# Feed-forward blocks multiplied by Strassen's scheme, and compression as a two tap filter

**Profile.** One profiled execution on the slowest core, in us unless ns is written; L12 is line 12 of the kernel. 1 busy time (PEld: TensorE's weight loads), 2 busy tenths in 40 slices (PEclk: granted clock), 3 DMA queues, 4 the chain that ended last, 5 costly groups with the idle time before them and its releaser, 6 DMA issues.

```text
span 1478.2 us, 23538 instructions
## 1 busy us (share of the span) xinstructions
PE 1395.5 (94%) x8962; PEld 1124.7 (76%) x8962; DVE 358.5 (24%) x931; ACT 307.9 (21%) x811; POOL 159.1 (11%) x268
## 2 busy tenths in 40 slices
PE   7999988999999999999989998899999999999995
PEld 4677766777769977777977777677776798777785
DVE  1222132335413311000222222423442241110003
ACT  1112242243310311000121223423431021110003
POOL 2100425000000000000301123320000010000000
PEclk9999999999999999999999999899999999999997
DMA  9997535596653766566956655457757547556640
GB/s 281 258 249 200 182 98 132 157 314 218 213 196 142 229 213 238 182 215 201 243 156 185 178 153 161 129 168 256 239 182 236 202 135 263 187 184 234 204 157 33
DMA packets 212771, 288.37 MB, mean 195 GB/s; under 512 B 14186, under 2 KB 201788, under 8 KB 211388
## 3 DMA queue, kind: packets, MB, share of 16 engines
q1 hardware_dynamic: 193573, 190.25, 42.5%
q10 hardware_dynamic: 9047, 71.53, 13.0%
q0 software_dynamic: 10048, 25.19, 6.4%
HBM read 277.03 MB, written 72.49 MB: 236 GB/s over the span
## 4 chain that ended last, share of the span: by engine, by line
PE 85%; DMA 5%; DVE 4%; SPq 2%; issue 2%; ACT 2%; ACTq 0%; DVEq 0%
PE psum L1645 77%; PE psum L1649 8%; DMA toep_scratch<-arena 3%; DMA w_ring<-in_w_in 1%; DMA yT<-in_cache_nsa_kv 1%; DMA w<-in_cmp_w 1%; SPq L577 1%; DVE pt L1502 0%; SPq L552 0%; SPq L532 0%; DVE logit L1393 0%; ACT xT L1212 0%; DVE logit L1558 0%; DVE arena L1601 0%; DVE logit L1374 0%
## 5 line engine op out<-in xcount | busy, mean ns | idle before, releaser
L1645 PE MATMUL psum<-arena,w_ring 128*128 128x144 f32 (+3 forms) x3584 | 679.5, 352 | 4.0 <-DVE arena L1622 2.3
L1645 PEld LDWEIGHTS psum<-arena,w_ring 128*128 128x128 f32 x3584 | 577.5, 190 | 106.7 <-issue 6.5
L1645 PE MATMUL psum<-xT,w_ring 128*128 128x288 f32 (+1 forms) x1472 | 362.4, 399 | 6.8 <-DMA w_ring<-in_w_in 3.8
L1645 PEld LDWEIGHTS psum<-xT,w_ring 128*128 128x128 f32 x1472 | 264.4, 190 | 80.8 <-issue 10.5
L1622 DVE TENSOR_TENSOR arena<-arena 128x288 f32 x64 | 29.3, 458 | 195.9 <-ACT arena L1224 195.9
L1224 ACT ACTIVATE arena<-psum 128x288 f32<-128x288 f32 x64 | 26.3, 412 | 193.3 <-PE psum L1645 193.3
L1649 PE MATMUL psum<-ident,regrouped 128*128 128x128 f32 x364 | 56.9, 288 | 2.5 <-ACT regrouped L944 1.8
L891 POOL TENSOR_TENSOR arena<-arena 128x144 f32<-128x144 f32 x24 | 11.7, 489 | 441.0 <-DVE arena L1617 439.9
L1649 PEld LDWEIGHTS psum<-ident,regrouped 128*128 128x128 f32 x364 | 45.1, 149 | 8.0 <-issue 3.3
L1626 DVE SCALAR_TENSOR_TENSOR arena<-arena,psum 128x288 f32<-128x288 f32 x12 | 4.9, 451 | 183.7 <-PE psum L1645 183.7
L1305 DVE COPY arena<-psum 128x512 f32<-128x512 f32 x58 | 39.9, 690 | 33.4 <-PE psum L1649 31.8
(11 more groups left out here) (252 smaller groups left out, 1151.7 us busy)
## 6 DMA issues: line engine op xcount, KB each, us to landing
w_ring<-in_w_ff SPq DMA_DIRECT2D x64, 1024.0 KB, 5.4
w_ring<-in_w_in SPq DMA_DIRECT2D x44, 1024.0 KB, 7.0
out<-in_cache_dil_w ACTq DMA_DIRECT2D x8, 1984.0 KB
w_ring<-in_w_o SPq DMA_DIRECT2D x8, 1024.0 KB, 7.5
out<-in_cache_nsa_win ACTq DMA_DIRECT2D x8, 992.0 KB
pages<-in_cache_nsa_kv POOLq DMA_DIRECT2D x32, 192.0 KB, 4.0
pages<-in_cache_nsa_kv SPq DMA_DIRECT2D x32, 192.0 KB, 5.0
arena<-in_cache_dil_w SPq DMA_DIRECT2D x46, 128.0 KB, 4.8
```

Of the source, the lines that this page charges most:

```text
L1645: return T.matmul(out, w, x, start=start, stop=stop, **kw)
```

**Starting point.**

- time, median of 3 runs: 1478.39 us (1478.23 to 1479.69)
- span of the profiled execution: 1478.2 us
- TensorE (PE) busy: 1395.5 us, 94%
- weight loads (PEld) busy: 1124.7 us, 76%
- VectorE (DVE) busy: 358.5 us, 24%
- ScalarE (ACT) busy: 307.9 us, 21%
- chain that ended last: PE 85%, DMA 5%, DVE 4%
- L1645 matmuls psum<-arena,w_ring, all shapes: 679.5 us busy, 4.0 us idle before them
- L1224 relu from PSUM on ScalarE, 128x288: 64 times, mean 412 ns
- stretch from 615 to 715 us (second feed-forward product of layer 0): PE busy 100.00 of 100.00 us, clock 1.00, 222 GB/s
- weight unit of 1024 KB, in_w_ff to w_ring: 64 times, 5.4 us from issue to landing

**Computes.**

```python
D_MODEL, D_FF, CMP_LEN, CMP_STRIDE, CMP_HID = 1024, 4096, 32, 16, 128
...
w1h = w1.reshape(2, 2, half, CMP_HID)
hid = jax.nn.gelu(jnp.einsum('bnchf,cfe->bnche', chunks[:, :-1], w1h[:, 0])
                  + jnp.einsum('bnchf,cfe->bnche', chunks[:, 1:], w1h[:, 1])
                  + pe_term[:, None, :])
cmp = jnp.einsum('bnche,ced->bnchd', hid, w2)
...
x = layer_norm(DN_ALPHA * x + mixed @ w_o, ln1_g, ln1_b)
h = jnp.square(jax.nn.relu(x @ w_ff1))
x = layer_norm(DN_ALPHA * x + h @ w_ff2, ln2_g, ln2_b)
```

**Change tried.** In 12 of 16 units of the first feed-forward product and 12 of 16 of the second, the 16 matmuls with 288 columns become seven block products of four matmuls with 144 columns (Winograd's form: weights and activations are each split into 2 x 2 blocks, the tokens in halves). VectorE forms the weight sums of every unit and the activation differences. In the first product ScalarE copies the running sum out of a bank between the products that add to it, and VectorE joins the parts and does relu and square in one operation. In the second all seven products sum in PSUM over four units, in seven regions of three banks, and are joined once in four units. The two relu and square loops, and the loops of matmuls, are written out.

In the compression, the chunks are kept as even and odd ones. Both heads go in one matmul; three products (odd chunks by the first half of the weights, even chunks by the second, and sums of neighbours by the sum of both halves) take the place of four. The first value loads of the next layer wait for the third quarter of the second product, as their buffer now holds differences, and several semaphores are merged.

```diff
+        tcmp = part(3 * TM_W + N_ZF * TOK, 4, 8, 2, CW2)
+        sum_a, sum_b = logit[:, 0:12 * CW2], pt[:, :, :].rearrange("p a b -> p (a b)")[:, 1152:1152 + 4 * CW2]
+        pair_sum = [v[:, 2 * CW2 * j:2 * CW2 * j + 2 * CW2].rearrange("p (q n) -> p q n", q=2) for v, n in ((sum_a, 6), (sum_b, 2)) for j in range(n)]
+        w1_sum = ring[:, 0:2, 1536:2048].rearrange("p a (b n) -> p a b n", b=4)
+        late_kept, both_kept = kt[:, 0, 0:2 * CW2], kt[:, 1, 0:2 * CW2]
...
+        def raw(s):
+            v = ring[:, s].rearrange("p (h k n) -> p h k n", h=2, k=4)
+            return v[:, 0, :, 0:128], v[:, 1, :, 0:128], v[:, 0, :, 128:256], v[:, 1, :, 128:256]
...
-                    for q in range(4):
-                        if g == 0 and q % 2 == 0:
-                            act.wait_ge(peb_ev.sem, peb_ev.after(l, q // 2 + 1))
-                        act.wait_ge(hid_mm.sem, hid_mm.after(l, 4 * g + q + 1))
-                        A.activation(hid[:, q, 0:n_hid], bank(q % 2, 0, n_hid), ACT.Gelu_apprx_tanh, bias=pe_b[:, q // 2:q // 2 + 1]).then_inc(hid_ev.sem, 1)
-                        if q == 0:
+                    n2 = 2 * ((n_hid + 1) // 2)
+                    for c in range(2):
+                        act.wait_ge(hid_mm.sem, hid_mm.after(l, 6 * g + 3 * c + 2))
+                        if c:
+                            act.wait_ge(both_ev.sem, both_ev.after(l, 2 * g + 1))
+                        A.copy(late_kept[:, 0:n2], bank(1 - c, 0, n2)).then_inc(late_ev.sem, 1)
+                        act.wait_ge(even_ev.sem, even_ev.after(l, 2 * g + c + 1))
+                        if g == 0:
+                            act.wait_ge(peb_ev.sem, peb_ev.after(l, c + 1))
+                        A.activation(hid[:, 2 * c:2 * c + 2, 0:n_hid], hid[:, 2 * c:2 * c + 2, 0:n_hid], ACT.Gelu_apprx_tanh, bias=pe_b[:, c:c + 1]).then_inc(hid_ev.sem, 1)
...
-                with act.Fori(0, 4) as j:
-                    roll(cache_dil_w512, d512_sample, bass.ds(2 * j, 2))
-                    for c in range(8):
-                        act.wait_ge(ff1_mm.sem, ff1_mm.after(l, 8 * j + (c + 1)))
-                        act.wait_ge(ff1_d.sem, ff1_d.after(l, 8 * j + (c - 1)))
-                        A.activation(relu[:, c % 2], bank(c, 0, TOK), ACT.Relu).then_inc(ff1_a.sem, 1)
-                for j, n in enumerate((1, 4, 8, 11)):
-                    act.wait_ge(ff2_mm.sem, ff2_mm.after(l, n))
-                    roll(cache_dil_w2048, d2048_sample, slice(j + 4, j + 5))
+                roll(cache_dil_w512, d512_sample, slice(0, 2))
+                for c in range(8):
+                    act.wait_ge(ff1_mm.sem, ff1_mm.after(l, c + 1))
+                    act.wait_ge(ff1_d.sem, ff1_d.after(l, c - 1))
+                    A.activation(relu[:, c % 2], bank(c, 0, TOK), ACT.Relu).then_inc(ff1_a.sem, 1)
+                for n in range(N_S1):
+                    b, q4 = 3 * (n % 2), quad[1 - n % 2]
+                    if n:
+                        act.wait_ge(ff1_d.sem, ff1_d.after(l, 8 + 2 * (n - 1)))
+                    act.wait_ge(st_mm.sem, st_mm.after(l, 6 * n + 1))
+                    A.copy(q4[:, 0], bank(b, 0, HALF)).then_inc(st_cp.sem, 1)
+                    act.wait_ge(st_mm.sem, st_mm.after(l, 6 * n + 2))
+                    A.copy(q4[:, 3], bank(b + 2, 0, HALF)).then_inc(st_cp.sem, 1)
+                    act.wait_ge(st_mm.sem, st_mm.after(l, 6 * n + 3))
+                    A.copy(q4[:, 1], bank(b, 0, HALF)).then_inc(st_cp.sem, 1)
+                    act.wait_ge(st_mm.sem, st_mm.after(l, 6 * n + 4))
+                    A.copy(kept_u[n % 2], bank(b, 0, HALF)).then_inc(st_cp.sem, 1)
+                    act.wait_ge(st_mm.sem, st_mm.after(l, 6 * n + 6))
+                    A.copy(q4[:, 2], bank(b, 0, HALF)).then_inc(st_cp.sem, 1)
+                    if n % 4 == 1:
+                        roll(cache_dil_w512, d512_sample, slice(n // 4 * 2 + 2, n // 4 * 2 + 4))
+                for q in range(3):
+                    act.wait_ge(ff2_mm.sem, ff2_mm.after(l, 4 * q + 4))
+                    if q:
+                        act.wait_ge(ff2_ev.sem, ff2_ev.after(l, q))
+                    A.copy(p1_kept, bank(bank_set(q)[0], 0, HALF)).then_inc(p1_ev.sem, 1)
+                    roll(cache_dil_w2048, d2048_sample, slice(q + 4, q + 5))
...
+                    def chunk_sums(c):
+                        if c == 0:
+                            dve.wait_ge(k_scores.sem, k_scores.after(l, 5 * g + 5))
+                            if g:
+                                dve.wait_ge(hid_mm.sem, hid_mm.after(l, 6))
+                        else:
+                            dve.wait_ge(hid_mm.sem, hid_mm.after(l, 6 * g + 3))
+                        dve.wait_ge(w_rdy[2 + c].sem, w_rdy[2 + c].after(l, w_count(f"cmp{c}")))
+                        w1 = ring[:, 2 + c].rearrange("p (h a b n) -> p h a b n", h=2, a=2, b=4)
+                        V.tensor_tensor(w1_sum, w1[:, 0], w1[:, 1], ALU.add)
+                        for a, b, v in ((0, 6, sum_a), (6, 8, sum_b)):
+                            last = V.tensor_tensor(v.rearrange("p (j q n) -> p q j n", q=2, n=CW2)[:, :, :, 0:m], tcmp[:, 2 * c:2 * c + 2, a:b, 0, 0:m], tcmp[:, 2 * c:2 * c + 2, a:b, 1, 0:m], ALU.add)
+                        last.then_inc(fir_in.sem, 1)
+                    chunk_sums(0)
...
+                    for c in range(2):
+                        early = bank(3 * c, 0, 2 * m).rearrange("p (q n) -> p q n", q=2)
+                        late = late_kept[:, 0:2 * m].rearrange("p (q n) -> p q n", q=2)
+                        hid2 = hid[:, 2 * c:2 * c + 2]
+                        dve.wait_ge(late_ev.sem, late_ev.after(l, 2 * g + c + 1))
+                        if c:
+                            dve.wait_ge(even_ev.sem, even_ev.after(l, 2 * g + 1))
+                        V.tensor_tensor(hid2[:, :, 1:2 * m - 2:2], early[:, :, 0:m - 1], late[:, :, 1:m], ALU.add)
+                        V.tensor_tensor(both_kept[:, 0:2 * m], bank(3 * c, 0, 2 * m), late_kept[:, 0:2 * m], ALU.add).then_inc(both_ev.sem, 1)
+                        if c == 0:
+                            chunk_sums(1)
+                        dve.wait_ge(hid_mm.sem, hid_mm.after(l, 6 * g + 3 * c + 3))
+                        dve.wait_ge(both_ev.sem, both_ev.after(l, 2 * g + c + 1))
+                        V.tensor_tensor(hid2[:, :, 0:2 * m - 1:2], bank(2 - c, 0, 2 * m).rearrange("p (q n) -> p q n", q=2),
+                                        both_kept[:, 0:2 * m].rearrange("p (q n) -> p q n", q=2), ALU.subtract).then_inc(even_ev.sem, 1)
...
+                def differences(b11, b12, b21, b22, t4, done):
+                    V.tensor_tensor(t4[0], b12, b11, ALU.subtract).then_inc(dlink.sem, 1)
+                    V.tensor_tensor(t4[2], b22, b12, ALU.subtract)
+                    dve.wait_ge(dlink.sem, dlink.after(l, links()))
+                    V.tensor_tensor(t4[1], b22, t4[0], ALU.subtract).then_inc(dlink.sem, 1)
+                    dve.wait_ge(dlink.sem, dlink.after(l, links()))
+                    V.tensor_tensor(t4[3], b21, t4[1], ALU.subtract).then_inc(done.sem, 1)
+                def weight_sums(n):
+                    if n >= N_ST:
+                        return
+                    s = n % 4
+                    a11, a12, a21, a22 = raw(s)
+                    s1, s2, s4 = wsum[n % 2][:, 0], wsum[n % 2][:, 1], wsum[n % 2][:, 2]
+                    name = f"ff1_{n + 4}" if n < N_S1 else f"ff2_{n - N_S1}"
+                    dve.wait_ge(w_rdy[s].sem, w_rdy[s].after(l, w_count(name)))
+                    V.tensor_tensor(s1, a21, a22, ALU.add).then_inc(dlink.sem, 1)
+                    dve.wait_ge(dlink.sem, dlink.after(l, links()))
+                    V.tensor_tensor(s2, s1, a11, ALU.subtract).then_inc(dlink.sem, 1)
+                    V.tensor_tensor(a21, a11, a21, ALU.subtract)
+                    dve.wait_ge(dlink.sem, dlink.after(l, links()))
+                    V.tensor_tensor(s4, a12, s2, ALU.subtract).then_inc(w_sum.sem, 1)
+                def h_differences(r):
+                    lo, hi = hT[:, 8 * r:8 * r + 4], hT[:, 8 * r + 4:8 * r + 8]
+                    if r == 3:
+                        dve.wait_ge(st_mm.sem, st_mm.after(l, 6 * N_S1))
+                    differences(lo[:, :, half(0)], lo[:, :, half(1)], hi[:, :, half(0)], hi[:, :, half(1)], t_h[r], h_diff)
+                dve.wait_ge(ln_out.sem, ln_out.after(l, 8))
+                differences(x1T[:, 0:4, half(0)], x1T[:, 0:4, half(1)], x1T[:, 4:8, half(0)], x1T[:, 4:8, half(1)], t_x, x_diff)
+                for c in range(8):
+                    dve.wait_ge(ff1_a.sem, ff1_a.after(l, c + 1))
+                    V.tensor_tensor(hT[:, c], relu[:, c % 2], relu[:, c % 2], ALU.mult).then_inc(ff1_d.sem, 1)
+                    if c == 4:
+                        weight_sums(0)
+                weight_sums(1)
+                dve.wait_ge(ff1_d.sem, ff1_d.after(l, 8))
+                h_differences(0)
```

(190 more changed lines are left out.)

40 lines of the change are left out of this document (19 added, 21 removed).

**Effect.** The kernel now needs 2.8% less time.

The kernel after takes 1438.21 us (median of 4 runs, 1434.20 to 1441.78) against 1479.04 us before on the same chip, a ratio of 0.9716 with a 95% interval of 0.9686 to 0.9745. It is faster by 41 us; 61 were forecast, and the time lies 6 us above the range.

What follows compares the result with a forecast made beforehand. TensorE's matmul columns were taken to bound the kernel: 38.7 us off the feed-forward units and about 28.7 off compression, together 67, against 3 us for missed hand-overs and 4 for compression's ends, gave 1418 us, range 1409 to 1432.

Steps and rivals of the forecast that it cites:

- TensorE sets the pace: Second feed-forward product: TensorE busy 100.00 of 100.00 us, so matmul columns count, and whether new hand-overs leave it waiting.
- weights must arrive at 1 MB per 7 us; one lands in 5.4: Feed-forward weight loads: each 1 MB load was said to land in 5.4 us, against 7 us per unit.
- a short matmul: Feed-forward products: 0.1245 us per 144-column record against 0.243 for 288; 0.81 us saved per unit, 38.7 over 48 units.
- compression: Compression, 115.5 us before: a quarter fewer columns saves about 28.7 us; wider subtraction and Gelu at four ends cost 4.
- VectorE's sums of weights: Four sums per unit, about 0.68 us each; with joining 4.2 us in a unit of 7, off the path.
- The closest hand-over of the first product: Copy waiting for the previous unit's relu and square: two copies, joining and signals about 1.8 us, against 2.0 of matmuls.
- the 3 us allowed for it: First feed-forward product: 3 us allowed for units in which the closest hand-over misses.
- The strongest way to the other side: First feed-forward product: copies between products not hidden, 3 us in each of 24 units, 72 us in all, giving 1483 us.

Runs made afterwards that it cites:

- one of 13.1 us beside a single copy: Changed kernel with the pair of window copies a quarter earlier, after units 4, 8, 8 and 12: 1410.44 us, ratio 0.9535 to the kernel before.

**Why the prediction was wrong.**

The main cause: the change moved two unrelated transfers to the worst place. Two copies of 1984 KB of window rows in main memory are started together after the twelfth unit of the second feed-forward product, beside the load of the last weight unit. That load took 25.4 and 17.8 us in the two layers, where it had taken about 8, and TensorE wanted it after 11.8: waits of 13.9 and 6.4 us, and about 5 us more at half clock behind them, 25.7 us in all between the same marks of the stage. The wait is what the load takes beyond the 11.8 us, and some 0.3 us: loads of 25.4 and 17.8 us, and one of 13.1 us beside a single copy, left waits of 13.93, 6.36 and 1.59 us. With the copies put back in their old places and all else as changed, the kernel took 1414.89 us and no wait for these weights was left, so the stream keeps up with the faster products; with only the copies moved, the kernel before went from 1479.14 to 1500.39 us.

- Right for the changed products: TensorE sets the pace, and what counts is its columns and its hand-overs. In two stretches of them it was busy 83.00 of 83.00 and 82.00 of 82.00 us.
- Wrong, the step that failed: "weights must arrive at 1 MB per 7 us; one lands in 5.4". This set a median of 64 loads against an average rate, and so no wait for weights stood in the sum. The load that decides is the one with the shortest deadline, in the last quarter of the second product (its last four units, run in two halves of the tokens), where three slots of half-width products give 11.8 us and not three units of about 7; and what runs beside it had changed, as the changed kernel's text shows: the call that starts a window copy stands at the end of each pass of ScalarE's loop over the quarters, and one more, `roll(cache_dil_w2048, d2048_sample, slice(7, 8))`, right behind the last pass. Of that loop the forecast weighs only the copies out of PSUM.
- Mis-sized, the other way: a short matmul. A record of 144 columns was priced at 0.1245 us, the busy time of a group over its records, which made halves 2.5% dearer than whole ones. But a group's busy time ends with the whole length of its last record, though the next group has started by then: in the kernel before, a group of 48 short records is shown with 6.04 us, and the next one starts 5.88 us after it (491.87 to 497.75 us), which is 0.1225 us for a record. From start to start a record of 288 columns takes 0.2425 us (330 starts in the 80 us from 620 to 700 us of the kernel before), so halves were 1.0% dearer. A unit saves 32 x 0.2425 - 6.86 = 0.90 us and not 0.81, 43.2 us over 48 units and not 38.7. A wait of 1.15 us in each layer for VectorE between the two products is gone too, which makes 45.5; undisturbed, with the copies spread, the feed-forward stages of both layers are 45.5 us shorter together.
- Right: compression, where a quarter fewer columns were to save 28.7 us and the new operations at the ends to cost 4, 24.7 in all. It saved 24.9. The wait for Gelu at its end grew from 2.3 to 5.8 us over four compressions.
- Right: VectorE's sums of weights stay off the path (0.684 to 0.691 us each, 0.68 was said). The closest hand-over of the first product, a copy, the joining and a copy again, held in every unit; the 3 us allowed for it were not spent.
- The strongest way to the other side, copies between the products that are not hidden, did not happen: each takes 0.278 us, and TensorE did not wait for them.

The sum, in spans: 45.5 + 24.9 - 25.7 = 44.7 us, and the profiled spans differ by 1478.2 - 1432.5 = 45.7. The products gave 10 us more than was forecast for them (4.5 by the price of a record, 2.3 by the waits for VectorE that are gone, 3 by the allowance that was not spent), which hid part of the loss. The range of 1409 to 1432 us would have held both kernels with the copies elsewhere (1414.89 and 1410.44 us).

What the transfers say of the delay: for the two copies ScalarE's queue shows 4.19 MB in 96 packets, some 44 KB each, which held 59.4% of the 16 engines' time in the 21 us around the load of layer 1, so 12.5 us; a load of 1 MB takes 5 to 8 us without them, and the sum is about the 17.8 us measured. In layer 0 page loads of the next layer (software queue, 27.3% of 26 us, 7.1 us) come on top, which is about the 7.6 us by which its wait is longer. This split is worked out from shares and was not tested by itself. The Trainium skill says, in "DMA: Bandwidth & Descriptors", section "Queues, rings and completion order", that each DMA engine goes round the queues that have work and drains a whole packet of one before it turns to the next; by that rule short packets of weights would wait behind long ones of the copies. The trace agrees in kind, as ScalarE's queue held 47.1% of the engines' time in layer 0 and the weights' queue 22.4%; the order in which an engine took the packets is not shown.

The changed kernel's median lies 4 us above its profiled run, and the runs of the three kernels with the new products spread over some 8 to 11 us each, as did those of the kernel before in the experiments (1475.00 to 1486.44 us). One profile each does not show why; that stays open.

**What to carry to other kernels.**

When loops are rewritten on an engine that also starts transfers, list where each transfer was started and where it is now, and set each beside the load with the shortest deadline, not beside the average rate. Price a stage by the distance between two starts in the timeline and not by a group's busy time over its records. When a speed-up of products falls short, look also at the stretches that were not changed: here the whole loss stood in a quarter whose products were the old ones.

**What was not expected of the hardware.**

- A wait of 13.93 us cost 17.0 us, and one of 6.36 cost 8.7. The granted clock stood at 0.50 when TensorE went on, and 64 records took 10.87 and 10.15 us where they take 8.00 at 1.00. The Trainium skill, "TensorE: Matmul & The Clock Gate", section "Part 1: The HAM clock gate", names the two levels, 1.2 and 2.4 GHz, and has the engine at the lower one after idling; the trace agrees with its 0.50.
- One copy of 1984 KB beside a load of 1024 KB let it land after 13.1 us, two after 25.4 in the same layer, though another engine's queue (ScalarE's) carried the copies.
- A matmul of 144 columns costs hardly more than half of one of 288: 0.1225 against 0.2425 us for a record from start to start, so halving the moving side cost 1.0% here, although every matmul has its own weight load (9986 matmul records and 9986 weight loads in the changed kernel).
